# A decoder step on eight cores: gate tiles beside keys and values, late cache copies, one plain block, sums on GpSimd

## The chip, the cores and the metric

One Trainium2 chip runs the program on eight NeuronCores at once. Each core has TensorE (PE), VectorE (DVE), ScalarE (ACT), GpSimd (POOL), SyncE (SP, which here only issues DMAs) and 16 DMA engines. The metric is device time in microseconds (us) of the slowest core; a profile is one further execution of the same program, read on its slowest core.

## What is computed

One layer of a decoder for a prompt of 512 tokens and for eight single new tokens, model width 1024, everything in float32. After an RMS norm one wide projection gives the parts of three mixers and three gates. Mixer A is a gated causal convolution of width 3, mixer B stick-breaking attention with eight heads (the new tokens read 2048 old keys and values through a page table), mixer C windowed attention with three groups of four heads and a relative-position bias. Then merge, output projection and an MLP. In short:

```
xn = rmsnorm(h, g); parts = split(xn @ w_in)              # conv 3x512, stick 3x512, dilated 3x768, gates 3x1024
gate[i] = sigmoid(parts[9 + i] + b_gate[i])
y_a = (B * conv3(C * H, state)) @ w_a                     # conv_w, causal, 3 taps
y_b = stick_breaking(q, k, v, pages) @ w_b
y_c = combine(dilated_attention(q, k, v, windows, bias)) @ w_c
h  = h + (gate[0]*y_a + gate[1]*y_b + gate[2]*y_c) @ w_out
h  = h + square(relu(rmsnorm(h) @ w_up)) @ w_down;  y = rmsnorm(h)
```

Also returned are the new keys and values, the shifted window caches (old rows copied on) and the convolution's state.

## The kernel before

Each core owns 64 of the 512 prompt tokens (every eighth) and one new token; with one row of padding that makes `W` = 66 rows. Keys and values of all 512 tokens are made on every core, everything else for the core's own 66 rows.

**Tiles.** All weights come in 148 tiles of 128 x 1024 words (`TILES`, lines 59 to 99), always a pair (1 MB) by one DMA into a ring of 6 pairs (`ring`). SP issues the pairs in order; pair n is issued when tile 2(n-5) is done (`load_pair`, line 542), and between the pairs SP issues other loads and stores at written-down places, each behind the waits that stand ahead of it. A tile holds eight blocks of 128 x 128, four of 128 x 256 or two of 128 x 512. The order is: `sk`, `sq`; then tiles of keys and values (`sv`, `dk`, `dv`, over 512 tokens, long on PE) with tiles of own rows between them; the convolution `cc`, `ch`, `cb`; the gates `g0`, `g1`, `g2` (two chunks of four tiles each); the branch projections `c`, `a`, `b`; `out`, `up`, `down`.

**Split and plain.** A float32 product is made of three fast ones: ACT rounds the weights to a high part (`whi`, five buffers, `make_high`), DVE subtracts it from the weights for the low part (`rlow`, over the raw tile, `make_low`), and PE multiplies high by high, high by low and low by high. `is_whole` (line 118) names the blocks that PE multiplies plainly from the raw tile, as slower float32, without ACT or DVE. For most tiles these are the last two of eight blocks of rows (`WHOLE`), which then need an unsplit copy of the other operand (`xw`, `mixw`, `hg`); the last two blocks of `b`, and the last eighth of a chunk of `down`, are plain too.

**Order.** ACT, DVE and PE each walk through the steps u = 0 to 148 in program order. At step u, PE multiplies tile u, ACT makes the high part of a tile three ahead, DVE the low part of a tile three ahead, and DVE takes the chunk that ended with tile u-1 out of its bank. `STAGES` (lines 178 to 199) hangs the attention's pieces on steps: `sz`, `st`, `so` are logits, turned weights and sums of stick-breaking; `dz`, `do` the same for the new token, fed by POOL's gathers of cache pages; `lx`, `lt`, `lo`, `slo` the dilated attention; a name with `_` is what ACT or DVE does after PE. Half steps lie in the middle of a tile of keys or values.

**Convolution.** `cc` and `ch` are taken by ACT (low columns) and DVE; DVE multiplies the two, and by the squared inverse root of the norm (`conv_inputs`), sums three taps (`convolve`), then multiplies by `cb`. `split_conv` splits the sum for `a`: ACT the high part, DVE the low one. PE's first branch tile `c` waits for all three `bins_lo`.

**Gates.** DVE adds the bias (`brow`, loaded late by SP) into `gate_in`; ACT takes the `Tanh` one step later.

**Copies.** POOL copies the 14 pieces of the window caches from DRAM to DRAM (`copy_pieces`), each behind the tile whose number stands in the list; the six last pieces are those of 534 KB and 445 KB. The same queue issues the gathers (`chunk`).

Of the kernel before, what the change touches and what calls it, by code (L numbers as in the profile page):

```python
# [19 lines left out]
P = 128  # L20
# [51 lines left out]
for _kind, _own in (("sv", [("dq", 0, COLS, k) for k in range(0, KC, 2)]),  # L72
                    ("dk", [("dq", 1, REST, 0), ("dq", 1, REST, 4), ("dk", 1, REST, 0), ("dk", 1, REST, 4)]),
                    ("dv", [("dv", 1, REST, 0), ("dv", 1, REST, 4)])):
    for _i, _k in enumerate(range(0, KC, 2)):
        cut(_kind, 0, KC, row_blocks=(_k,))
        if _i < len(_own):
            _own_kind, _chunk, _width, _own_k = _own[_i]
            cut(_own_kind, _chunk, KC, _width, (_own_k,))
for _t in range(4):  # L80
    cut("cc", _t, KC, P)
    cut("ch", _t, KC, P)
for _t in range(4):
    cut("cb", _t, KC, P)
for _b in range(3):
    for _n in range(2):
        cut(f"g{_b}", _n, KC)
# [15 lines left out]
WARM_UP = 17  # L103
SQUARES = 4
# [8 lines left out]
WHOLE = (6, 7)  # L113
# [56 lines left out]
def on_scalar(key):  # L170
# [7 lines left out]
STAGES = [(6, "ks", 0), (7, "ks_", 0), (7, "ok", 0), (13, "ks", 1), (13, "ks_", 1), (21, "ks", 2), (21, "ks_", 2), (25, "ok", 1),  # L178
          (27, "ks", 3), (27, "ks_", 3)]
STAGES += [(STAT_STEP + 0.5, "stat", 0), (8, "tq", 0), (10.5, "dz", 0), (10, "sz", 0), (12.5, "dz", 1), (12, "sz", 1),  # L180
# [5 lines left out]
           (29, "do_", 0), (30, "dred", 0), (31, "dred_", 0)]  # L186
STAGES += [(30, "tdq", 0), (31, "tdq_", 0), (31, "tdq", 1), (32, "tdq_", 1), (32, "tdk", 0), (33, "tdk_", 0), (34, "dvs", 0), (35, "dvs_", 0)]
STAGES += [(41, "lx", 0), (42, "lx_", 0), (43, "lxe", 0), (43, "lx", 1), (44, "lx_", 1), (45, "ln", 0), (45, "lxe", 1), (46, "sl", 0),
           (47, "ln", 1), (47, "lt", 0), (48, "lt_", 0), (48, "sl_", 0), (49, "sle", 0), (49, "lt", 1), (50, "lt_", 1), (50, "sln", 0),
           (52, "slt", 0), (52, "lo", 0), (53, "slt_", 0), (53, "lo_", 0), (54, "slo", 0), (55, "slo_", 0), (56, "split_sb", 0),  # L190
           (58, "split_dil", 0)]
STAGES += [(LAST["ch", 3] + 1, "conv", 0), (LAST["cb", 1] + 2, "split_conv", 0)]
# [58 lines left out]
def decoder_step(nc, x, o):  # L251
    ctx = ExitStack()
    with ctx:
# [40 lines left out]
        later = place("later", [P, P])  # L294
        selhd = place("selhd", [GH, 2, P])
        maskb = place("maskb", [P, S], BF16)
        sbias = place("sbias", [GH, NG * (P + 1)])
        kwin = place("kwin", [P, NG, 2, P])
        pages = place("pages", [P, PAGES], I32)
        pagef = place("pagef", [P, PAGES])  # L300
# [10 lines left out]
        put("ahead_of_vwin", [P, 3 * D])  # L311
        vwin = put("vwin", [P, NG, 2 * P])
# [13 lines left out]
        tg = kv_of()("tg", [W, 3, D])  # L326
# [8 lines left out]
        convu, convy, convt = put("convu", [P, 4, 3, W]), put("convy", [P, 4, W]), put("convt", [P, 4, W])  # L335
        convv = put("convv", [P, 3 * W])
        brow = [put(f"brow{b}", [W, D]) for b in range(2)]
        put = slots_of()
        put("ahead_of_bias2", [P, 10 + 2 * KC, 2, W])
        brow.append(put("brow2", [W, D]))  # L340
# [4 lines left out]
        xsq, xacc, mask = put("xsq", [P, SQUARES, XW]), put("xacc", [P, OWN + XW]), put("mask", [P, S])  # L345
        put = stick_of()
# [4 lines left out]
        gate_in = put("gate_in", [W, 2, COLS])  # L351
# [23 lines left out]
        xvar, xscr = put("xvar", [P, NRS - RC]), put("xscr", [P, NRS - RC])  # L375
        put = lg_of()
# [37 lines left out]
        cvec_in, mask_in, pages_in, small_in, bias_in = (sem(n) for n in ("cvec_in", "mask_in", "pages_in", "small_in", "bias_in"))  # L414
# [12 lines left out]
        brow_in = [sem(f"brow_in{b}") for b in range(3)]  # L427
# [3 lines left out]
        act_done, dve_done = sem("act_done"), sem("dve_done")  # L431
# [4 lines left out]
        u_made, y_conv, cb_made = sem("u_made"), sem("y_conv"), sem("cb_made")  # L436
# [96 lines left out]

        def rows_of(e):

            return slice(HD * e, HD * e + HD)
# [4 lines left out]
        def _(sp):  # L541
# [23 lines left out]
            for n in range(2, NPAIR):  # L565
# [3 lines left out]
                if n == KV_END // 2 + RING + 1:  # L569
                    sp.wait_ge(tile_done, KV_END)  # L570
                    for b in range(2):
                        sp.dma_start(brow[b][:], x["bgate"][b]).then_inc(brow_in[b], 16)
                    sp.wait_ge(kv_used, 8)
                    sp.dma_start(xtok[:], x["xtok"]).then_inc(xtok_in, 16)
                    sp.dma_start(bias[:].rearrange("p a b -> p (a b)"), x["bias"]).then_inc(bias_in, 16)
                    sp.dma_start(vwin[:], x["vwin"]).then_inc(vwin_in, 16)
                if n == FIRST["out", 0] // 2 + RING:
                    await_taken(sp, "slo")
                    await_taken(sp, "lo")
                    sp.wait_ge(gate_made, 6)  # L580
# [16 lines left out]
                if n == LAST["ch", 3] // 2 + RING + 6:  # L597
                    sp.wait_ge(bins_lo, 1)
                    sp.wait_ge(conv_out, 32)
                    sp.dma_start(brow[2][:], x["bgate"][2]).then_inc(brow_in[2], 16)  # L600
# [10 lines left out]
        def _(pool):  # L611
# [20 lines left out]
            nc.gpsimd.tensor_copy(pads, qz[:].rearrange("p k q -> p (k q)")[:, 0:12 * 6].rearrange("p (k r w) -> p k r w", k=12, r=3)  # L632
# [3 lines left out]
            for m in (ident, identb):  # L636
                nc.gpsimd.affine_select(out=m[:], in_=m[:], compare_op=ALU.not_equal, fill=1.0, base=0,
                                        pattern=[[-1, P]], channel_multiplier=1).then_inc(consts_made, 1)
            copies = iter(COPIES)
# [29 lines left out]
        def _(act):  # L669
# [70 lines left out]
            for name, dst in (("later", later), ("selhd", selhd), ("sbias", sbias)):  # L740
                act.dma_start(dst[:], x[name]).then_inc(small_in, 16)
            act.dma_start(kwin[:], x["kwin"]).then_inc(kwin_in, 16)
# [149 lines left out]
            def gate(b, n):  # L892

                await_taken(act, (f"g{b}", n))
                if (b, n) == (0, 0):
                    act.wait_ge(v_out, 16)
# [95 lines left out]
        def _(dve):  # L992
# [139 lines left out]
            def take(chunk):  # L1132
# [782 lines left out]
```

## Time and profile before

| | us |
|---|---|
| time, median of 3 runs (lowest to highest) | 351.55 (351.26 to 352.53) |
| the profiled execution | 350.68 |
| its span on the slowest core | 348.9 |
| spans of the eight cores | 345.8 to 348.9 |
| PE busy, DVE busy | 336.5, 243.7 |
| ACT busy, POOL busy | 191.1, 46.9 |

The span runs from a core's first instruction to its last; the profiled execution's time has 1.8 us more. Busy times of matmuls have modelled ends that overlap, so PE's real pace is read from the starts of its instructions. DMA work is not in the engines' busy times. The mean granted clock of TensorE was 0.994 to 0.999 on the eight cores.

### The profile page before, as it was taken

To read this page: it belongs to the slowest core of one execution; us is meant where nothing else is said; L and a number is where in the kernel's file an instruction comes from. 1 tells how busy PE (TensorE), PEld (TensorE's weight loads), DVE (VectorE), ACT (ScalarE), POOL (GpSimd) and SP (SyncE) were. 2 spreads that over 40 slices of the span, in tenths; PEclk is the share of its full clock that TensorE was granted. 3 is DMA by queue.
4 is the path that set the end of the run, shared out by engine and by line. 5 is a ranking of instruction groups with operands and counts; after the bars stand their busy time and mean duration, and the time that the engine had idled before them with its cause. 6 is when DMAs were issued, how large, how long until landed. Compare 5 with 4: busy or idle time off the path is not lost.

```text
span 348.9 us, 4958 instructions; the slowest of 8 cores (345.8 to 348.9 us)
## 1 busy us (share of the span) xinstructions
PE 336.5 (96%) x1877; PEld 239.0 (69%) x1881; DVE 243.7 (70%) x330; ACT 191.1 (55%) x292; POOL 46.9 (13%) x62
## 2 busy tenths in 40 slices
PE   7799999999999999999999999989999999999993
PEld 7677667677989888899855654444545454656992
DVE  0689793458859662576989567897778776968662
ACT  2779543455474452454169555743566647766531
POOL 3007401437310273010000000000000000000000
PEclk9899999999999999999999999999999999999999
DMA  7999896786997579779999889999999999999931
GB/s 199 338 326 319 274 278 228 187 286 174 254 282 253 181 250 300 245 217 251 325 346 319 271 302 320 343 321 326 349 342 334 349 332 348 341 333 341 302 127 31
DMA packets 18365, 98.10 MB, mean 281 GB/s; under 512 B 2955, under 2 KB 3287, under 8 KB 9237
## 3 DMA queue, kind: packets, MB, share of 16 engines
q1 hardware_dynamic: 13973, 83.38, 72.7%
q0 software_dynamic: 3776, 13.89, 13.7%
q10 hardware_dynamic: 592, 0.51, 0.5%
q8 instruction: 15, 0.25, 0.3%
q14 instruction: 9, 0.07, 0.1%
HBM read 96.82 MB, written 6.44 MB: 296 GB/s over the span
## 4 chain that ended last, share of the span: by engine, by line
PE 82%; DVE 9%; issue 3%; ACT 3%; DMA 2%; DVEq 0%; ACTq 0%
PE bankM L1371 49%; PE bankB L1371 25%; DVE rlow L1001 4%; PE bankR L1371 3%; PE bankZ L1371 3%; DMA ring<-in_w_dram 2%; ACT whi L678 1%; PE bankB L1374 1%; PE bankR L1374 1%; DVE mtmp L1004 1%; DVE lg L1004 1%; DVE mix L1001 1%; DVE convt L1001 1%; DVE lstat L1262 1%; DVE convy L1001 0%
## 5 line engine op out<-in xcount | busy, mean ns | idle before, releaser
L1001 DVE TENSOR_TENSOR rlow<-ring,whi 128x1024 fp32r<-128x1024 f32 (+1 forms) x124 | 143.9, 1181 | 41.3 <-ACT whi L678 40.4
L678 ACT ACTIVATE whi<-ring 128x1024 fp32r<-128x1024 f32 (+1 forms) x124 | 122.1, 1018 | 34.4 <-DMA ring<-in_w_dram 23.4
L1371 PE MATMUL bankM<-whi,xm 128*66 128x512 f32 (+1 forms) x132 | 42.2, 383 | 0.0
L1371 PE MATMUL bankM<-whi,hids 128*66 128x256 f32 (+1 forms) x168 | 38.9, 324 | 0.0
L1371 PE MATMUL bankM<-whi,hgs 128*66 128x512 f32 x96 | 35.4, 422 | 0.1
L1371 PE MATMUL bankB<-xsh,whi 128*128 128x512 f32 (+1 forms) x64 | 25.4, 397 | 2.9 <-DVE xsl L1004 2.9
L1371 PE MATMUL bankM<-rlow,hids 128*66 128x256 f32 (+1 forms) x84 | 26.7, 318 | 0.0
L1371 PE MATMUL bankB<-whi,xsh 128*128 128x256 f32 (+1 forms) x72 | 26.3, 365 | 0.0
L1371 PEld LDWEIGHTS bankM<-whi,hids 128*66 128x66 f32 x168 | 21.9, 136 | 5.8 <-issue 0.6
L1371 PEld LDWEIGHTS bankM<-whi,xm 128*66 128x66 f32 x132 | 17.8, 136 | 11.8 <-issue 2.9
L1371 PE MATMUL bankB<-rlow,xsh 128*128 128x256 f32 (+1 forms) x72 | 24.8, 344 | 0.0
L1371 PE MATMUL bankB<-whi,xsl 128*128 128x256 f32 (+1 forms) x72 | 24.7, 344 | 0.0
L618 POOL DMA_INDIRECT kv<-in_kpool_dram,offs x16 | 18.1, 1131 | 46.1 <-DVE offs L1087 22.1
L1371 PE MATMUL bankB<-xsh,rlow 128*128 128x512 f32 (+1 forms) x64 | 24.2, 378 | 0.0
L1371 PE MATMUL bankB<-xsl,whi 128*128 128x512 f32 (+1 forms) x64 | 24.2, 378 | 0.0
L1371 PE MATMUL bankM<-rlow,xm 128*66 128x512 f32 (+1 forms) x66 | 23.8, 361 | 0.0
L1371 PE MATMUL bankM<-xm,whi 128*128 128x396 f32 (+1 forms) x72 | 21.1, 356 | 0.0
L618 POOL DMA_INDIRECT kv<-in_vpool_dram,offs x16 | 18.4, 1148 | 18.8 <-PE bankZ L1371 14.8
L1371 PEld LDWEIGHTS bankM<-whi,hgs 128*66 128x66 f32 x96 | 13.2, 137 | 10.6 <-issue 2.6
L1371 PE MATMUL bankM<-rlow,hgs 128*66 128x512 f32 x48 | 18.9, 393 | 0.0
L1371 PE MATMUL bankM<-ring,xw 128*66 128x512 f32 (+1 forms) x44 | 18.3, 537 | 0.0
L1371 PE MATMUL bankM<-xm,rlow 128*128 128x198 f32 (+1 forms) x72 | 17.6, 250 | 0.0
(267 smaller groups left out, 546.3 us busy)
## 6 DMA issues: line engine op xcount, KB each, us to landing
ring<-in_w_dram SPq DMA_DIRECT2D x71, 1024.0 KB, 7.7
ring<-in_w_dram SPq DMA_DIRECT2D x6, 512.0 KB, 8.9
xr<-in_x_dram SPq DMA_DIRECT2D x8, 257.0 KB, 10.0
out_win_k_dram<-in_win_k_dram POOLq DMA_DIRECT2D x3, 534.0 KB, 6.6
out_win_v_dram<-in_win_v_dram POOLq DMA_DIRECT2D x3, 534.0 KB, 8.1
brow<-in_bgate_dram SPq DMA_DIRECT2D x3, 264.0 KB
bias<-in_bias_dram SPq DMA_DIRECT2D x1, 704.0 KB, 16.5
out_win_k_dram<-in_win_k_dram POOLq DMA_DIRECT2D x1, 445.0 KB, 7.6
```

Source lines behind the costliest of these rows:

```text
L618: nc.gpsimd.indirect_dma_start(out=kv[:, n % 2, j, :], out_offset=None, in_=x["kpool" if n < 4 else "vpool"], in_offset=bass.IndirectOffse ...
L678: return nc.scalar.activation(out, in_, ACT.Copy, **kw)
L1001: return nc.vector.tensor_tensor(out, a, b, op)
L1004: return nc.vector.scalar_tensor_tensor(out, a, scalar, b, op0, op1)
L1262: nc.vector.tensor_reduce(lstat[:, jp, 0:1], lg[:, jp, :], AX.X, ALU.max, negate=True).then_inc(l_max, 1)
L1371: return nc.tensor.matmul(out, lhsT, rhs, start=start, stop=stop, **kw)
L1374: return nc.tensor.transpose(out, in_, ident[0:rows, 0:rows])
```

## The change

The gates' first sixteen tiles (`g0`, `g1`) move from behind the convolution to between the key and value tiles, two tiles of own rows after each tile of keys or values; the rest of `dq`, `dk` and `dv` follows, and all stages of the attention get new steps. `WHOLE` becomes one block instead of two, so a second block is split in all tiles that had two plain ones, and the last two blocks of `a` become plain, multiplied with `convy` itself. The gates' biases are loaded into the buffers in which the gates are made (`gates`, and `last_gate` for `g2`); the `Tanh` of `g0` and `g1` waits for steps 60 to 63. POOL multiplies the convolution's input by the squared root, sums the taps and multiplies by `cb`. Eleven of the fourteen cache copies go out behind later tiles, the last at tile 64. `kwin` is loaded by SP and not by ACT, as are `selhd` and `sbias`; `xtok`, `bias` and `vwin` stay on SP and come at another pair.

```diff
 REST = NG * GH * HD - COLS
-for _kind, _own in (("sv", [("dq", 0, COLS, k) for k in range(0, KC, 2)]),
-                    ("dk", [("dq", 1, REST, 0), ("dq", 1, REST, 4), ("dk", 1, REST, 0), ("dk", 1, REST, 4)]),
-                    ("dv", [("dv", 1, REST, 0), ("dv", 1, REST, 4)])):
+BESIDE = {"sv": (("dq", 0, COLS), ("g0", 0, COLS)), "dk": (("g0", 1, COLS), ("g1", 0, COLS)),
+          "dv": (("g1", 1, COLS), ("dq", 1, REST))}
+for _kind, _chunks in BESIDE.items():
+    _own = [(kind, chunk, width, k) for kind, chunk, width in _chunks for k in range(0, KC, KC * P // width)]
     for _i, _k in enumerate(range(0, KC, 2)):
         cut(_kind, 0, KC, row_blocks=(_k,))
-        if _i < len(_own):
-            _own_kind, _chunk, _width, _own_k = _own[_i]
+        for _own_kind, _chunk, _width, _own_k in _own[2 * _i:2 * _i + 2]:
             cut(_own_kind, _chunk, KC, _width, (_own_k,))
+for _kind in ("dk", "dv"):
+    cut(_kind, 1, KC, REST)
 for _t in range(4):
     cut("cc", _t, KC, P)
     cut("ch", _t, KC, P)
 for _t in range(4):
     cut("cb", _t, KC, P)
-for _b in range(3):
-    for _n in range(2):
-        cut(f"g{_b}", _n, KC)
+for _n in range(2):
+    cut("g2", _n, KC)
...
+GATE_BIAS_AT = 8
...
-WHOLE = (6, 7)
+WHOLE = (7,)
...
-    return kind == "b" and kc in (2, 3) or kind not in ("a", "b", "c") and kc in WHOLE
+    return kind in ("a", "b") and kc in (2, 3) or kind not in ("a", "b", "c") and kc in WHOLE
...
+STAGES += [(60 + _n, "gate", _n) for _n in range(4)]
+STAGES += [(LAST["cb", 1] + 3, "split_conv", 0)]
...
+                if n == GATE_BIAS_AT:
                     for b in range(2):
-                        sp.dma_start(brow[b][:], x["bgate"][b]).then_inc(brow_in[b], 16)
+                        sp.dma_start(gates[:, b, :], x["bgate"][b]).then_inc(gate_bias_in[b], 16)
+                if n == KV_END // 2 + 3:
                     sp.wait_ge(kv_used, 8)
                     sp.dma_start(xtok[:], x["xtok"]).then_inc(xtok_in, 16)
                     sp.dma_start(bias[:].rearrange("p a b -> p (a b)"), x["bias"]).then_inc(bias_in, 16)
+                    sp.dma_start(kwin[:], x["kwin"]).then_inc(kwin_in, 16)
                     sp.dma_start(vwin[:], x["vwin"]).then_inc(vwin_in, 16)
+                if n == KV_END // 2 + RING:
+                    sp.wait_ge(tile_done, KV_END)
+                    sp.dma_start(sbias[:], x["sbias"]).then_inc(sbias_in, 16)
+                    sp.dma_start(selhd[:], x["selhd"]).then_inc(selhd_in, 16)
+                    await_bank(sp, "sz3")
+                    sp.wait_ge(own_k_made, 1)
+                    sp.dma_start(last_gate[:], x["bgate"][2]).then_inc(gate_bias_in[2], 16)
...
+            def tt(out, a, b, op):
+                return nc.gpsimd.tensor_tensor(out, a, b, op)
+
+            def scale_conv_input(t):
+
+                pool.wait_ge(convv_used, t + 1)
+                u = convu[:, t].rearrange("p r w -> p (r w)")
+                link(tt(u, u, rs_square[:], ALU.mult))
+
+            def convolve():
+
+                for r in (1, 2):
+                    link(nc.gpsimd.tensor_copy(convu[:, :, r, OWN], st[:, :, 2 - r]))
+                link(nc.gpsimd.tensor_copy(conv_new[:], convu[:, :, 0, OWN - 1:OWN + 1]))
+                tt(convy[:], convu[:, :, 0, :], along(convw[:, 2, :], W), ALU.mult).then_inc(u_made, 1)
+                pool.wait_ge(u_made, 1)
+                for r in (1, 2):
+                    link(tt(convt[:], convu[:, :, r, :], along(convw[:, 2 - r, :], W), ALU.mult))
+                    link(tt(convy[:], convy[:], convt[:], ALU.add))
+
+            def gate_conv(n):
+
+                await_taken(pool, ("cb", n))
+                tiles = slice(2 * n, 2 * n + 2)
+                link(tt(convb[:, tiles], convb[:, tiles], over(rs_own, 2), ALU.mult))
+                tt(convy[:, tiles], convy[:, tiles], convb[:, tiles], ALU.mult).then_inc(cb_made, 1)
...
-            copy_pieces(11)
+            copy_pieces(12)
             chunk(3)
             chunk(4)
-            copy_pieces(15)
+            copy_pieces(18)
             chunk(5)
-            copy_pieces(17, 19, 21, 23)
+            copy_pieces(20)
             chunk(6)
             chunk(7)
-            copy_pieces(26, 28, 30, 32, 34)
+            copy_pieces(30, 36)
+            for t in range(4):
+                scale_conv_input(t)
+            copy_pieces(54)
+            convolve()
+            copy_pieces(56)
+            for n in range(2):
+                gate_conv(n)
+            copy_pieces(58, 60, 62, 64)
...
+                part = gate_columns(b, slice(COLS * n, COLS * n + COLS))
+                nc.scalar.activation(part, part, ACT.Tanh, scale=0.5).then_inc(gate_made, 1)
...
-                    if n == 0:
-                        dve.wait_ge(y_conv, 1)
-                    tiles = slice(2 * n, 2 * n + 2)
                     of_high, of_low = parts(await_chunk(dve, chunk), 2)
-                    dst = convt[:, tiles]
+                    dst = convb[:, 2 * n:2 * n + 2]
                     link(nc.vector.tensor_copy(dst, of_low))
                     tt(dst, dst, of_high, ALU.add).then_inc(taken(chunk), 1)
-                    await_taken(dve, chunk)
-                    link(tt(dst, dst, over(rs_own, 2), ALU.mult))
-                    tt(convy[:, tiles], convy[:, tiles], dst, ALU.mult).then_inc(cb_made, 1)
...
                     b = int(kind[1])
-                    dve.wait_ge(brow_in[b], 16)
-                    if b:
-                        dve.wait_ge(gate_made, 2 * b + n - 1)
-                    stt(gate_in[:, n, :], await_chunk(dve, chunk)[0:W, :], rs[0:W, RC + 5:RC + 6], brow[b][:, COLS * n:COLS * n + COLS],
-                        ALU.mult, ALU.add).then_inc(taken(chunk), 1)
+                    dve.wait_ge(gate_bias_in[b], 16)
+                    part = gate_columns(b, slice(COLS * n, COLS * n + COLS))
+                    stt(part, await_chunk(dve, chunk)[0:W, :], rs[0:W, RC + 5:RC + 6], part, ALU.mult, ALU.add).then_inc(taken(chunk), 1)
...
-                if kind == "b":
-                    return osb[:, kc, :]
+                if kind in ("a", "b"):
+                    return {"a": convy, "b": osb}[kind][:, kc, :]
```

## Rows read from the trace of the kernel before

**Rows 1.** Busy time of each engine over the span (share of the span, instructions).
```profile
PE 336.5 (96%) x1877; PEld 239.0 (69%) x1881; DVE 243.7 (70%) x330; ACT 191.1 (55%) x292; POOL 46.9 (13%) x62
```

**Rows 2.** Who waited for whom: us in total, times, longest; waits of TensorE.
```profile
PE bankM L1371 <- DVE mtmp L1004: 1.1, 1, 1.1
...
PE bankM L1371 <- DVE mixs L1004: 0.7, 1, 0.7
```

**Rows 3.** Chain that ended last, in order of time: start us, us, what.
```profile
193.26 3.45 PE bankB L1371 x24
...
199.94 1.77 PE bankB L1371 x16
...
287.19 0.25 PE bankB L1374 x4
287.43 5.89 PE bankM L1371 x22
...
299.72 43.28 PE bankM L1371 x264
```

**Rows 4.** Timeline of TensorE: start us, us, engine, line, operation, out<-in, shape, count.
```profile
146.65 0.37 PE L1371 MATMUL bankM<-xm,whi 128*128 128x396 f32 x1
...
146.95 0.85 PE L1371 MATMUL bankM<-xw,ring 128*128 128x198 f32 x4
147.64 0.28 PE L1374 MATMUL bankB<-ident,own_dq 66*128 66x66 f32 x2
...
164.69 0.31 PE L1371 MATMUL bankM<-xm,whi 128*128 128x132 f32 x1
...
166.48 0.31 PE L1371 MATMUL bankM<-xm,whi 128*128 128x132 f32 x1
...
217.43 0.79 PE L1371 MATMUL bankM<-whi,bins 128*66 128x512 f32 x1
...
286.10 0.63 PE L1371 MATMUL bankM<-whi,hgs 128*66 128x512 f32 x2
...
286.79 0.39 PE L1371 MATMUL bankM<-whi,hgs 128*66 128x512 f32 x1
```

**Rows 5.** Groups by line and shape, count | busy us, mean ns | idle before.
```profile
L1001 DVE TENSOR_TENSOR rlow<-ring,whi 128x1024 fp32r<-128x1024 f32 x109 | 130.4, 1220 | 36.3 <-ACT whi L678 35.7
...
L1001 DVE TENSOR_TENSOR rlow<-ring,whi 128x512 fp32r<-128x512 f32 x3 | 2.0, 677 | 0.0
...
L1001 DVE TENSOR_TENSOR convy<-convy,convt 128x264 f32<-128x264 f32 x2 | 0.9, 432 | 0.1
...
L897 ACT ACTIVATE tg<-gate_in 66x512 f32<-66x512 f32 x6 | 3.8, 629 | 8.0 <-DVE gate_in L1004 8.0
...
L649 POOL DMA_DIRECT2D out_win_v_dram<-in_win_v_dram x7 | 3.9, 554 | 18.0 <-PE bankB L1371 13.4 <-PE bankM L1371 4.7
...
L632 POOL CAST xm<-qz 128x72 fp32r<-128x72 f32 x1 | 0.2, 250 | 0.0
```

**Rows 6.** Stretches: length, busy us (instructions) by engine, TensorE's granted clock, DMA share, GB/s.
```profile
160.00:190.00 30.00, 29.26 (x183) 21.08 (x182) 26.76 (x47) 16.36 (x25) 0.00 (x0) 1.00 1.00 316
190.00:220.00 30.00, 30.00 (x137) 17.61 (x136) 20.75 (x30) 17.89 (x27) 0.00 (x0) 1.00 0.91 304
...
270.00:300.00 30.00, 30.00 (x128) 15.90 (x127) 22.47 (x26) 18.73 (x25) 0.00 (x0) 1.00 1.00 342
```

**Rows 7.** DMA queues from 99.0 to 105.5 us: packets, MB, share of 16 engines.
```profile
q0 software_dynamic: 213, 0.87, 52.6%
q1 hardware_dynamic: 108, 0.75, 49.4%
```

**Rows 8.** Timelines of ACT, DVE and TensorE at the end of the weight ring.
```profile
334.34 1.04 ACT L678 ACTIVATE whi<-ring 128x1024 fp32r<-128x1024 f32 x1
...
332.21 4.62 DVE L1001 TENSOR_TENSOR rlow<-ring,whi 128x1024 fp32r<-128x1024 f32 x4
...
341.10 1.89 PE L1371 MATMUL bankM<-ring,hidw 128*66 128x256 f32 x8
```

More of the change, by code:

```diff
@@ L293, in decoder_step @@
         ones = place("ones", [P, P])
[L294 to L300, printed above, removed]
+        gates = place("gates", [W, 2, D])
         offs = place("offs", [P, PAGES], I32)
@@ L310, in decoder_step @@
         put = pages_of()
-        put("ahead_of_vwin", [P, 3 * D])
-        vwin = put("vwin", [P, NG, 2 * P])
+        put("ahead_of_kwin", [P, D + 2 * LW])
+        kwin, vwin = put("kwin", [P, NG, 2, P]), put("vwin", [P, NG, 2 * P])
         slots_of = region(2 * KC * S)
@@ L325, in decoder_step @@
         kT, v, k1T, v1 = (put(n, [P, a, b]) for n, a, b in (("kT", 4, S), ("v", 4, S), ("k1T", 2, S), ("v1", 4, 2 * P)))
-        tg = kv_of()("tg", [W, 3, D])
+        last_gate = kv_of()("last_gate", [W, D])
         put = slots_of()
@@ L334, in decoder_step @@
         put("ahead", [P, 10 + 2 * KC, 2, W])
-        convu, convy, convt = put("convu", [P, 4, 3, W]), put("convy", [P, 4, W]), put("convt", [P, 4, W])
+        convy, convb = put("convy", [P, 4, W]), put("convb", [P, 4, W])
+        convu, convt = put("convu", [P, 4, 3, W]), put("convt", [P, 4, W])
         convv = put("convv", [P, 3 * W])
[L337 to L340, printed above, removed]
+        sbias, selhd = put("sbias", [GH, NG * (P + 1)]), put("selhd", [GH, 2, P])
         stick_of = region(4608)
@@ L375, in decoder_step @@
         xvar, xscr = put("xvar", [P, NRS - RC]), put("xscr", [P, NRS - RC])
+        later, maskb = put("later", [P, P]), put("maskb", [P, S], BF16)
         put = lg_of()
@@ L426, in decoder_step @@
         rs_made, gate_made, xtok_in, gfin_in = (sem(n) for n in ("rs_made", "gate_made", "xtok_in", "gfin_in"))
-        brow_in = [sem(f"brow_in{b}") for b in range(3)]
+        gate_bias_in = [sem(f"gate_bias_in{b}") for b in range(3)]
+        sbias_in, selhd_in = sem("sbias_in"), sem("selhd_in")
         xroot_made = sem("xroot_made")
@@ L532, in thrice, with gate_columns @@
             return ap.rearrange("p (r w) -> p r w", r=3)
+        def gate_columns(b, cols):
+            return gates[:, b, cols] if b < 2 else last_gate[:, cols]
         def rows_of(e):
@@ L739, in _ @@
             own_samples()
-            for name, dst in (("later", later), ("selhd", selhd), ("sbias", sbias)):
-                act.dma_start(dst[:], x[name]).then_inc(small_in, 16)
-            act.dma_start(kwin[:], x["kwin"]).then_inc(kwin_in, 16)
+            act.dma_start(later[:], x["later"]).then_inc(later_in, 16)
             def x_root(_):
@@ L894, in gate @@
                 await_taken(act, (f"g{b}", n))
-                if (b, n) == (0, 0):
-                    act.wait_ge(v_out, 16)
-                nc.scalar.activation(tg[:, b, COLS * n:COLS * n + COLS], gate_in[:, n, :], ACT.Tanh, scale=0.5).then_inc(gate_made, 1)
+                part = gate_columns(b, slice(COLS * n, COLS * n + COLS))
+                nc.scalar.activation(part, part, ACT.Tanh, scale=0.5).then_inc(gate_made, 1)
                 if (b, n) == (2, 1):
@@ L908, in mix_high @@
             def mix_high(n):
-                key, k = f"tm{n}", 4 - 2 * n
+                key, k = f"tm{n}", 4 - n
                 src = wide(await_bank(act, key), 4, W)
@@ L950, in _ @@
                           lt_=dilated_turned, lo_=dilated_out, slt_=sample_dilated_turned, split_sb=split_sb, split_dil=split_dil,
-                          split_conv=split_conv, tm_=mix_high, th_=h_high, tu_=hidden_high,
+                          split_conv=split_conv, gate=lambda i: gate(i // 2, i % 2), tm_=mix_high, th_=h_high, tu_=hidden_high,
                           hsq=lambda n: sum_squares(("out", n), hstat, hsq_made),
@@ L976, in _ @@
                     conv_low(kind, n)
-                elif gated[0:1] == "g":
-                    gate(int(gated[1]), gate_chunk)
+                elif gated == "g2":
+                    gate(2, gate_chunk)
                 for stage, n in PLAN_HALF[u] + PLAN[u]:
@@ L1164, in take @@
                     src = await_chunk(dve, chunk)[0:W, :]
-                    gate = tg[:, "abc".index(kind), cols]
+                    gate = gate_columns("abc".index(kind), cols)
                     dst = mix[:, cols] if kind == "c" else mtmp[:]
```

70 lines of the change are left out of this document (28 added, 42 removed), and 8 rows, old and new, of the table STAGES.

## The prediction

> **What bounds the kernel now.** I read the busy times first, then the chain of waits in order of time, then TensorE's timeline instruction by instruction, and last the DMA stretches. The busy line gives PE 96% [rows 1], but ends of matmuls are modelled, so this alone proves little. The chain settles it: the MLP stretches are unbroken PE, 5.89 us for one `up` chunk with 0.25 us of turning beside it, 43.28 us for all of `down` [rows 3]. From 160 to 190 us the chain runs over DVE, yet PE is busy 29.26 of 30.00 us there [rows 6]: DVE delivers late but hardly costs anything, 0.74 us. The waits of PE itself that are worth naming are 1.1 us for `mtmp` and 0.7 us for `mixs` in the merge [rows 2]. So the order is: PE's own work, then about 2.5 us of stalls. PE ends at 341.10 + 1.89 = 343.0 us, the span at 348.9.
>
> A second bound lies close behind. From 270 to 300 us the DMA engines are busy 1.00 at 342 GB/s [rows 6]. The last pair's first half is split by ACT from 334.34 on, as soon as it has landed, and by DVE until 332.21 + 4.62 = 336.83; PE needs it one tile (1.4 us) before 341.10, at 339.7 [rows 8]. The margin of the weight stream at the end is 2.9 us.
>
> **The change, part by part.**
>
> *One plain block of eight.* A split block of 512 columns is three multiplications; three follow each other in 286.79 - 286.10 = 0.69 us [rows 4]. An `up` chunk holds six split blocks and two plain ones, so a plain block costs (5.89 - 6 x 0.69) / 2 = 0.87 us [rows 3]. Each block that turns from plain to split saves 0.17 to 0.18 us of PE. With `WHOLE` cut to one, these are one in `sq`, one in `dq`, six in the gates, two in `out`, eight in `up`: 18; the four of `a` go the other way. Net 14 x 0.17 = 2.4 us. Three blocks of 256 columns save half each, 0.25 us together. In `cc` and `ch` a split block takes 146.95 - 146.65 = 0.30 and the two plain ones 147.64 - 146.95 = 0.69 [rows 4], 0.045 saved in each of 8 tiles: 0.4 us. For the four `cb` blocks I have no separate row: between a loss of 0.05 and a gain of 0.05 each, taken as nothing. PE work falls by 3.0 us, 2.0 of it ahead of the branch projections.
>
> What the split costs elsewhere: 0.68 us of DVE a block [rows 5], and the same columns on ACT, which is busy 55% against DVE's 70% [rows 1]. In `up`, DVE would have three subtractions of 1.22 and one of 0.68, 4.34 us, in a chunk of 5.89 + 0.25 - 0.17 = 5.97 us; that leaves 1.6 us for the chunk's two short operations, which fit if together they take no longer than one large subtraction, my estimate. So `up` stays with PE, and this edit costs nothing while that cover of about 0.4 us a chunk lasts; without it each chunk would lose what it gains, 8 x 0.17 = 1.4 us.
>
> *`a`'s last blocks plain.* PE pays 4 x 0.17 = 0.7 us (already in the net) and DVE is spared two subtractions of 1.22 just where PE waits 1.1 and 0.7 us for it [rows 2, 5]. Bounds of the gain are 0 and 1.8 us; I take 0.8, nearer the middle, since the wait for `mtmp` hangs on two subtractions in front and the one for `mixs` on ACT as well.
>
> *Convolution's sums on GpSimd.* DVE loses five operations of 0.43 us and eleven shorter ones [rows 5]; that takes away the 0.74 us of 160 to 190. POOL's price for them has no row. The lower bound is DVE's 0.43 us for 264 columns; the upper, from POOL's cast of 72 columns in 0.25 us, is 0.92 us for one operand and 1.84 for two [rows 5]. I take 0.9, the row of POOL's own engine, one operand's price. The chain after the last `ch` product is then three short copies at 0.25, five operations of 0.9, four half ones, and the issue of two cache copies at 0.55 that stand between them in POOL's queue: 8.2 us. What waits is ACT at step 60 (`split_conv`), and behind it ACT's high parts of tiles 64 on. Until then PE has four `cb` tiles of 166.48 - 164.69 = 1.79, `lo` 3.45, `slo` 1.77 and two gate tiles of 1.39: 15.2 us [rows 3, 4]. So 7 us to spare; cost nothing.
>
> *Sixteen gate tiles between key and value tiles.* The totals of PE and DMA stay. The added splits (1.22 on DVE for 1.39 of PE) fall in a stretch where key and value tiles give PE far more work than DVE has. I cost it at nothing; bounds are a loss of 1 us where a softplus chain and a subtraction collide and a gain of 1 us at the seam. `xtok`, `bias`, `kwin` and `vwin` now go out behind pair 24, in that stretch of slow PE tiles, where the ring can bear a late pair.
>
> *The waits and moved steps.* SP's new waits before `xtok` and `last_gate` (`kv_used`, `sz3`, `own_k_made`) have the ring's pairs 25 and 28 queued behind them, and with these PE's tiles 50 and 56; what they wait for is some tiles older than the pair just issued, so they pass. ACT now runs four `Tanh` at steps 60 to 63, with a table load, instead of one a chunk: four at 0.63 and four high parts at 1.04 make 6.7 us beside four `g2` tiles of 1.39 each, 5.6 [rows 5, 8]. ACT falls behind by 1.1 us and the table load, and its lead of three tiles, 4.2 us, covers that: nothing taken from 0 up to 2.5 us, the four `Tanh` in full.
>
> *Copies to tile 64.* This is the dangerous part. Five copies (three of 534 KB, two of 445, 2.55 MB) now follow tiles 56 to 64, and from tile 55 on the ring's loads are what the last third lives on. Price of a copy: from 99.0 to 105.5 us the engines were full, 0.75 MB of weights and 0.87 MB of copies went through [rows 7]; at 342 GB/s the weights take 2.2 us, so the copies took 4.3 us, 5 us a MB. Five copies: 12.6 us. Bounds: 7.5 us at 342 GB/s counted once, 15 us counted as read and write.
>
> When does this begin? PE starts `c` at 217.43 before [rows 4]; it gains 2.0 us of work and 0.7 of stall by then, so 214.7 after. Between tile 55 and `c` lie two `cb` tiles (3.6), eight `g2` tiles (eight blocks twice, 14 x 0.69 + 2 x 0.87 = 11.4), `lo` and `slo` (5.2) and under 1 us of turning: 21.2 us. Tile 55 ends at 193.5, and pair 33 is issued there. From then on 41 pairs of 1.05 MB at 342 GB/s take 125.8 us, the copies 12.6, `gfin` 0.8: the last byte comes at 332.7. The last pair's first half is some 1.5 us ahead of it and its landing, an estimate, as much behind its last byte. Then 334.34 to 336.83, 2.5 us, for the split [rows 8], one tile of 1.4 and the plain tile of 1.7: PE's end by DMA is 338.3.
>
> **The sum.** By PE: -3.0 work, -0.7 and -0.8 stalls, 343.0 becomes 338.5. By DMA: 338.3. Two bounds that meet leave no margin where there were 2.9 us, and each late pair is then paid by PE: between 0 and 2.9 us, I take 1.2. The change is -3.3 us. The profiled execution took 350.68 (348.9 of span and 1.8 around it), 0.9 below the median of the three runs, 351.55; a difference carries over, so 351.55 - 3.3 = 348.2 us.
>
> **The rivals.**
>
> *A, the forecast,* 348.2 (346.9 to 349.6): PE and the weight stream end together.
>
> *B, the copies stay hidden:* the DMA engines are only 0.91 busy from 190 to 220 us [rows 6], and if copies fit into such holes PE's 4.5 us are kept: 347.0 (down to 345.6 if all the stalls go). Against it: those holes come from the ring being full, and the copies start as it empties.
>
> *C, DMA becomes the bound.* From 160 to 190 us full engines moved only 316 GB/s [rows 6], with mixed transfers. At the middle of 316 and 342 a pair takes 3.19 us, 41 pairs 4.9 us more: PE ends at 343.2, no change, 351.7; at 316 throughout, 10.3 us more, 5.6 us slower than before. For it: the margin is 2.9 us already.
>
> *D, POOL is late.* DVE's subtraction and POOL's sums both read two operands from SBUF. If they take turns, each of the twelve POOL operations waits behind a 1.22 us subtraction, 14.6 us, and the chain of 8.2 becomes 22.8 against 15.2: `split_conv` holds ACT, the high parts of the next tiles come 7.6 us late, and -3.3 turns to +4.3: 355.9. It decides from 1.9 us per full POOL operation (7 x 1.9 + 1.85 = 15.2). For it: nothing in the trace shows POOL computing beside DVE. Against it: DVE's subtractions don't fill its time. The Trainium skill (SBUF — State Buffer, Who interferes with whom) speaks for D: a DVE instruction with two SBUF inputs and a GpSimd instruction that reads SBUF exclude each other, and the later one waits for the whole of the other. By that rule the turns are taken whenever two meet; no run here shows how often.
>
> **Chances.** A 0.42, B 0.25, C 0.19, D 0.14. About 0.5%, 1.8 us, is what a measurement can tell from no change: faster means under 349.8. A gives 0.40 of it and B 0.25; same takes 0.02 of A and 0.15 of C; slower 0.04 of C and D. That is 0.65, 0.17, 0.18. The range 345.7 to 352.0 holds A, B and most of C, 0.8.
>
> **What would show it.** An `up` chunk of 23 instead of 22 PE pieces in about 5.72 us shows the block price. PE's start of `c` near 214.7 shows the first part. Waits of ACT `whi` for `ring` in `down`, and a smaller margin before the last tile, show the stream's price; if ACT never waits there, B is right; if PE has gaps in `up` already, C. An idle ACT ahead of `bins<-convy`, released by POOL, shows D. Wrong altogether would be gaps of PE before tile 46, which I cost at nothing.

## The result, and the profile after

The changed kernel took 357.37 us (median of 4 runs, 356.90 to 358.25) against 351.99 for the kernel before beside it: 1.016 times as long, 95% interval 1.013 to 1.019. I had forecast 348.2, with a range up to 352.0. The prediction was wrong, in sign too.

The first lines, from the page of the kernel after: busy times, the shares of the chain that ended last, ACT's group of weight splits (count | busy us, mean ns | idle before), and the ring's loads (KB, us from issue to landing).

```profile
PE 337.0 (95%) x1898; PEld 242.5 (68%) x1898; DVE 251.4 (71%) x331; ACT 201.2 (57%) x308; POOL 63.9 (18%) x78
...
PE 80%; DMA 10%; DVE 6%; ACT 2%; issue 2%; DVEq 0%; ACTq 0%
...
L723 ACT ACTIVATE whi<-ring 128x1024 fp32r<-128x1024 f32 (+3 forms) x140 | 132.2, 982 | 49.4 <-DMA ring<-in_w_dram 45.1
...
ring<-in_w_dram SPq DMA_DIRECT2D x71, 1024.0 KB, 10.7
```

PE's busy time is that of [rows 1] to half a microsecond, in a span 6.4 us longer: PE waits. (This core also lost 3.1 us at half the clock from 197.5 us on, so its busy time does not show the saved work.) ACT stands idle 45.1 us for ring loads, and these take 10.7 us each from issue to landing. The chain of the slowest core (3) shows where (start us, us, what):

```profile
208.66 8.79 PE bankM L1389 x34
217.44 0.02 issue
217.46 16.11 DMA ring<-in_w_dram
...
292.27 5.69 PE bankM L1389 x23
...
324.29 13.04 DMA ring<-in_w_dram
```

Against [rows 3], an `up` chunk has 23 pieces in 5.69 us instead of 22 in 5.89. But at 217.46, where `c` begins, the chain changes from PE to a ring load of 16.11 us, and again to one of 13.04 in `down`. The stretches of the same core, to be held against [rows 6], show what the DMA engines did meanwhile (length; busy us of PE, PEld, DVE, ACT, POOL; granted clock, DMA share, GB/s):

```profile
160.00:190.00 30.00, 30.00 (x222) 28.19 (x221) 24.19 (x39) 17.54 (x38) 5.70 (x4) 1.00 0.80 255
190.00:220.00 30.00, 30.00 (x166) 22.71 (x166) 18.41 (x30) 18.80 (x32) 11.64 (x18) 0.89 0.87 227
270.00:300.00 30.00, 30.00 (x138) 17.16 (x137) 26.24 (x31) 21.48 (x31) 0.00 (x0) 1.00 1.00 345
```

From 160 to 190 us PE no longer stalls (30.00 for 29.26), and the engines that were full are 0.80 busy. That is not because copies left: of the 9.4 MB that were moved there before, only 0.19 MB were copies; other tiles stand in this stretch now, and SP's queue brings 7.6 MB instead of 9.2. From 190 to 220 us the engines move 227 GB/s where it was 304, copies included. What PE then waits for longest is DVE's `mtmp`, behind those late loads: 1.1 us in [rows 2], and on core 5 of after (us in total, times, longest):

```profile
PE bankM L1389 <- DVE mtmp L1046: 5.8, 1, 5.8
```

In some runs of several kernels below, and in most or all of `e1`, `e4` and `g3`, all cores of one die or of both ran at a lower granted clock; I give times and cores without that.

### The profile page after: what moved, and what is told of

It is laid out like the page before. It is cut to its first block, busy times and chain, and to the rows that moved or that the text cites. A ratio compares the mean times of both kernels' runs of the same rounds, so it can differ in the third digit from the quotient of the medians.

```text
span 355.3 us, 5049 instructions; the slowest of 8 cores (352.2 to 355.3 us)
## 1 busy us (share of the span) xinstructions
PE 337.0 (95%) x1898; PEld 242.5 (68%) x1898; DVE 251.4 (71%) x331; ACT 201.2 (57%) x308; POOL 63.9 (18%) x78
## 4 chain that ended last, share of the span: by engine, by line
PE 80%; DMA 10%; DVE 6%; ACT 2%; issue 2%; DVEq 0%; ACTq 0%
PE bankM L1389 45%; PE bankB L1389 26%; DMA ring<-in_w_dram 10%; PE bankR L1389 4%; DVE rlow L1043 3%; PE bankZ L1389 3%; PE bankB L1392 1%; ACT whi L723 1%; PE bankR L1392 1%; DVE h L1043 1%; DVE mix L1043 0%; DVE mtmp L1046 0%; ACT square L969 0%; ACT y L723 0%; DVE mixs L1046 0%
## 5 line engine op out<-in xcount | busy, mean ns | idle before, releaser
L1043 DVE TENSOR_TENSOR rlow<-ring,whi 128x1024 fp32r<-128x1024 f32 (+3 forms) x140 | 155.3, 1135 | 58.8 <-ACT whi L723 57.7
L723 ACT ACTIVATE whi<-ring 128x1024 fp32r<-128x1024 f32 (+3 forms) x140 | 132.2, 982 | 49.4 <-DMA ring<-in_w_dram 45.1
L1389 PE MATMUL bankM<-whi,xm 128*66 128x512 f32 (+1 forms) x154 | 47.9, 375 | 0.0
L1389 PE MATMUL bankM<-whi,hgs 128*66 128x512 f32 x112 | 39.9, 414 | 0.9 <-DVE hgs L1043 0.9
L621 POOL DMA_INDIRECT kv<-in_kpool_dram,offs x16 | 22.0, 1377 | 48.7 <-PE bankZ L1389 22.7
L1389 PEld LDWEIGHTS bankM<-whi,xm 128*66 128x66 f32 x154 | 20.9, 138 | 11.8 <-issue 1.8
L1389 PE MATMUL bankM<-rlow,xm 128*66 128x512 f32 (+1 forms) x77 | 27.9, 363 | 0.0
L1389 PE MATMUL bankM<-xm,whi 128*128 128x396 f32 (+1 forms) x84 | 24.3, 355 | 0.0
L1389 PE MATMUL bankM<-rlow,hgs 128*66 128x512 f32 x56 | 22.0, 393 | 0.0
L1389 PEld LDWEIGHTS bankB<-whi,xsh 128*128 128x128 f32 x72 | 14.6, 202 | 4.9 <-issue 2.6
## 6 DMA issues: line engine op xcount, KB each, us to landing
ring<-in_w_dram SPq DMA_DIRECT2D x71, 1024.0 KB, 10.7
ring<-in_w_dram SPq DMA_DIRECT2D x6, 512.0 KB, 12.9
```

Source lines behind the costliest of these rows:

```text
L621: nc.gpsimd.indirect_dma_start(out=kv[:, n % 2, j, :], out_offset=None, in_=x["kpool" if n < 4 else "vpool"], in_offset=bass.IndirectOffse ...
L723: return nc.scalar.activation(out, in_, ACT.Copy, **kw)
L1043: return nc.vector.tensor_tensor(out, a, b, op)
L1389: return nc.tensor.matmul(out, lhsT, rhs, start=start, stop=stop, **kw)
```

## The experiments

Two theories at first. **L**: the copies moved behind tile 54 starve the weight ring. **E**: the added splits and GpSimd's sums cost it, and the copies are hidden. A full-clock core, in what follows, is one whose granted clock stayed at 1.00 from tile 7 to the last tile. Of such cores (with a star: of one whose clock fell after a wait) I list how long the tiles took, from the counter that PE's last matmul of each tile raises (end of one tile to end of the other, us). By the order of the changed kernel the stages are the key-value stage, the convolution tiles, `lo` to the last gate tile, `c` to `b`, `out`, `up`, `down`. In before and `f4` the convolution is tiles 30 to 41 and all gate tiles come behind it, so against the other rows only the sum of their first three columns compares (169.9 us in before, 167.5 in after).

```
kernel, core               7-45  45-57  57-65  65-75  75-83  83-115  115-147   sum
before, 1                 130.5   27.7   11.7   16.0   13.3    49.4     46.3  294.9
after, 5 *                117.8   32.5   17.2   23.5   13.4    49.2     48.2  301.7
e1_copies_early, 3 *      117.8   40.6   17.2   15.4   13.0    48.8     46.3  299.2
e2_copies_spread, 3       117.8   32.5   17.2   15.4   13.0    48.8     46.3  291.0
e3_copies_left_out, 2     117.8   32.5   17.2   15.4   13.1    48.8     46.5  291.2
f1_two_groups, 7          117.8   32.5   17.2   15.4   13.1    48.8     46.3  291.1
f2_two_plain, 5           118.9   32.8   17.5   16.0   13.3    49.3     46.3  294.1
f4_before_one_plain, 4    129.7   28.8   11.3   16.0   13.5    49.1     46.4  294.8
g1_narrow_later, 4        117.8   32.5   17.2   15.4   13.0    48.8     46.3  291.1
g3_late_and_sparse, 6 *   117.8   32.5   17.2   15.4   13.7    61.1     49.5  307.2
```

After and f1 differ in where the last eight copies start, six of them behind tile 54 or later in after, and agree to 0.1 us up to tile 65. Then after loses 8.1 us in `c`, `a`, `b`, 0.3 in `out`, 0.4 in `up`, 1.9 in `down`: 10.6 us in all, before rounding.

**Where the copies go, or none at all.** The edits, all in GpSimd's program:

```
after  copy_pieces(30, 36)  sums  copy_pieces(54) ... copy_pieces(56) ... copy_pieces(58, 60, 62, 64)
e1     copy_pieces(30, 32, 34, 36, 38, 40, 42, 44), then all sums
e2     copy_pieces(28, 32, 36, 39, 42, 46), sums with copy_pieces(49), copy_pieces(52) among them
e3     copy_pieces(30, 36), then all sums; the last six copies left out
e4     (before)  copy_pieces(17, 19, 21) ... copy_pieces(54, 56, 58, 60, 62, 64)
```

> The changed kernel, but the last eight cache copies wait for tiles 30, 32, ..., 44 instead of 30, 36, 54, ..., 64, so that they lie in the key-value stage again. Theory L (late copies): six copies, 3.1 MB, hold up the weight stream between 195 and 225 us, and the 16.1 us that the chain stands on a ring load from 217.5 us is theirs. Then most of the loss goes: 348 to 351 us, the chain's share of ring loads back from 10% to 2 or 3%, TensorE's granted clock 1.00 from 20 to 340 us. The DMA engines were only 0.51 busy from 130 to 140 us and 0.70 from 175 to 195, some 10 us of room for 16 us of copies, so up to 2 us may be lost again before tile 46. Theory E (engines): the loss is in the added splits on ACT and DVE and the sums on GpSimd, 14.3 us of POOL instead of 8.2, and the copies are hidden as before. Then the time stays at 356 to 358.

357.06 us. The late waits are gone (15.4 from tile 65 to 75), but 8.1 us are lost in the convolution tiles instead. The chain of core 3 has the row, and the stretches around it on that core show PE waiting at full clock and then working at half:

```profile
148.73 22.01 DMA ring<-in_w_dram
```

```profile
160.00:172.00 12.00, 7.51 (x56) 7.27 (x54) 3.57 (x4) 4.19 (x10) 0.05 (x1) 1.00 0.99 247
172.00:179.00 7.00, 6.45 (x23) 6.48 (x24) 4.33 (x7) 3.28 (x7) 1.51 (x1) 0.51 1.00 288
```

So L missed the time by 6 us: it is not enough to put the copies early. The time lies in E's range, but not for E's reason: the loss moved with the copies. Eight of them within fourteen tiles, beside the 1.8 MB that SP sends there, starve the ring just as six late ones do.

> The changed kernel, but the last eight cache copies wait for tiles 28, 32, 36, 39, 42, 46, 49 and 52, three of them between the multiplications on GpSimd in the cc and ch tiles, where the DMA engines were 0.70 busy. Theory L: 347 to 350 us; if room in the DMA engines is all that counts, a little less than with the copies at tiles 30 to 44; if an early end of the copies counts, a little more. Theory E: 356 to 358 us, as the changed kernel.

350.90 us, 0.998 of before (0.996 to 1.001), 0.9 above the range of L. E falls: the whole change is there, and the loss is gone. Core 3 has no wait left (291.0), but core 0 needed 34.9 instead of 32.5 us from tile 45 to 57, with a ring load of 19.12 us on its chain from 150.01 on.

> The changed kernel without its last six copies (3.1 MB that waited for tiles 54 to 64): that part of the cache outputs isn't written. The rest is as in the changed kernel. Theory L: the weight stream ends 16 us earlier than 339.8, far ahead of PE, so PE alone sets the end, at 338.5 by my sum, 346 to 348 us in all; ACT waits for the ring next to nothing in down. Theory E: 355 to 357 us.

348.58 us, 0.991 of before (0.989 to 0.994), 0.6 above the range of L and far from E's. Six copies are thus worth 8.8 us of the 357.4.

> The kernel before, with its last six cache copies waiting for tiles 54, 56, ..., 64 instead of 23, 26, ..., 34, and nothing else of the change. Theory L: at 5 to 6.3 us a MB the copies put 15 to 19 us of DMA after 190 us, where the engines had 3 us of room and the weight stream 2.9 us of margin at the end; 9 to 13 us slower, 360 to 364 us. A stream that is ahead (the ring full at 195 us) can take off no more than one ring, some 3 us. Theory E: the copies cost nothing where they are, 351 to 353 us.

The cores took 360.0 to 365.8 us in the profiled run, where those of the kernel before beside it took 345.4 to 351.0: some 15 us more. With nothing of the change but late copies, it is worse than the change. L holds, at more than its price of 9 to 13 us.

**The other parts, with the copies out of the way.** `f1` is the changed kernel with `copy_pieces(26, 29, 31, 33, 46)`, 49, 51 and 53 between GpSimd's multiplications. `f2` and `f3` are `f1` with one part undone, `f4` is before with one part done:

```
f2, f4   WHOLE = (6, 7) and (7,), with k = 4 - 2 * n and k = 4 - n; in f2 the blocks 2 and 3 of a split again
f3       link(tt(u, u, rs_square[:], ALU.mult)), convolve() and the two products of cb back on nc.vector
```

> The changed kernel, but the last eight copies wait for tiles 26, 29, 31, 33 and 46, 49, 51, 53, so that none is issued between tiles 34 and 45, where 1.8 MB of token rows, bias and window tables go out behind pair 24. Theory L (a copy is free where the ring is full and the engines idle, and is paid wherever it meets other transfers): in the kernel with the copies spread evenly the chain stood 19 us on one ring load from 150 us, and some cores lost 2 to 4 us between tiles 41 and 49; that goes, and the time is 347 to 349.5 us, as with the copies left out (348.6). Rival: it is the slowest of eight cores that counts, and what holds the evenly spread kernel at 350.9 is the spread of starts and of granted clocks, not the copies; then 350 to 351.5.

349.41 us, 0.994 of before (0.992 to 0.996): faster than both kernels, and not to be told from the kernel without the copies, whose interval overlaps. The rival is partly right too: three of its eight cores in the profiled run fell to half the clock near 197 us, which the runs on the clock, below, take up.

> As the kernel with the copies at tiles 26 to 33 and 46 to 53, but two plain blocks of eight again and the last blocks of a split, as before the change. My block price says that TensorE's work grows by 3.0 us and that nothing else on the path changes, so 2.5 to 3.5 us more than with one plain block, an up chunk 22 instead of 23 pieces and 5.9 instead of 5.7 us. Rival: the added splits on DVE and ACT, 0.68 us a block, eat the gain, and the two kernels agree within 0.8 us.

350.35 us, 0.998 (0.995 to 1.000), so about 1 us more, less than expected, and the intervals overlap; but on full-clock cores 294.1 for 291.1, the 3.0 us. The time is that of the slowest of eight cores, and `f1` has more cores with a fallen clock than `f2` (three against one behind tile 45).

> As the kernel with the copies at tiles 26 to 33 and 46 to 53, but the convolution's sums on DVE again (four products of 198 columns, three short copies, five operations of 264 columns, four of 132), and none on GpSimd. If the sums on GpSimd are hidden and DVE had them nearly for nothing, the two agree within 0.8 us, with DVE's late deliveries of 160 to 190 us at most 0.7 us more here. Rival: DVE is what PE waits for between tiles 46 and 60, then 1 to 4 us more than with the sums on GpSimd. Rival: GpSimd and DVE hinder each other, then 1 to 3 us less.

352.20 us, 1.002 of before (1.000 to 1.003), 2.8 us more than `f1`: the first rival. DVE's lateness itself is the smaller part of it. On every core PE now stands 1.08 to 1.09 us ahead of the turned sample weights, and on every core the clock falls near that place; on cores 4 to 7 tiles 57 to 65 take 20.0 to 22.9 us instead of 17.2:

```profile
196.71 0.48 PE L1400 MATMUL bankB<-ident,slog 4*128 4x4 f32 x3 [1.09 <-DVE sself L1310]
```

```profile
185.00:197.00 12.00, 10.91 (x106) 0.99 0.99 264
197.00:204.00 7.00, 7.00 (x28) 0.50 0.71 259
```

(Core 4 of `f3`: a row of PE's timeline, then stretches with PE's busy time, granted clock, DMA share, GB/s.)

> The kernel before with one plain block of eight and nothing else (the last blocks of a stay split). By the block price TensorE's work falls by 18 x 0.17 + 0.25 + 0.4 = 3.7 us; 347.5 to 349 if nothing is late. Rival: the order of the gate tiles matters, since the gates stand in one row behind the convolution there and DVE now has 0.68 us more for each of their eight chunk ends, in a stage where it is 0.9 busy already; then 350 to 352 and PE waits for rlow between 160 and 217 us.

350.96 us, 0.999 (0.997 to 1.000). 3.7 us of work were to be spared and 0.1 arrives. The full-clock core saves 0.8 us up to tile 45, 0.3 from 57 to 65 and 0.9 in the later `up` chunks; it loses 1.1 in tiles 45 to 57, which are gate tiles here, 0.3 in `out` and 0.6 in the first two `up` chunks. The place in the gate tiles is the rival's, but PE waits there for DVE's `lg` and `slog` (1.3 and 1.0 us where before had 0.4 and 0.3), not for `rlow`. In this order the block edit does not pay. That moving the gate tiles alone makes it pay isn't shown, since `f4` also leaves the sums on DVE and the last blocks of `a` split.

**The clock at 197 us, the start, and sparse late copies.**

```
g1   (f1) (57, "slt"), (57, "lo"), (58, "slt_"), (58, "lo_"), (59, "slo"), (60, "slo_") two tiles later each, split_dil at step 64
g2   g1 with WARM_UP = 24 instead of 17
g3   (after) copy_pieces(54), convolve(), both products of cb, copy_pieces(62, 70, 78, 88, 98)
```

> As the kernel with the copies at tiles 26 to 33 and 46 to 53, but the turned sample weights (slt) and the dilated sums (lo, slo) run two tiles later, behind the first two g2 tiles instead of right behind the last cb tile. There three of eight cores dropped to half the granted clock at 196.6 to 197.3 us and lost 2.9 to 4.6 us between tiles 57 and 65 (20.2 and 21.8 us for 17.2), and with the sums on DVE, where PE stood 1.09 us ahead of slt, the cores did so in the profiled run one and all. Theory N (the pause ahead of slt behind a stretch of short products of 66 and 132 columns is what comes before the fall): with wide products of 512 columns in between there is no fall between 190 and 210 us, the undisturbed core stays at 291 us from tile 7 to the end, and the time falls to 347 to 348.5 us. Rival: the fall has nothing to do with that place, and comes a little later or as often; 349.5 to 350.5 us.

0.988 of before (0.983 to 0.993); before took 353.5 on this chip, `g1` 347.6 to 352.3. No core of the profiled run falls between 190 and 210 us. Core 4 of `f1` and core 4 of `g1`, in the same stretches:

```profile
185.00:197.00 12.00, 12.00 (x114) 1.00 0.97 261
197.00:204.00 7.00, 7.00 (x30) 0.52 0.94 339
```

```profile
185.00:197.00 12.00, 12.00 (x114) 1.00 0.98 245
197.00:204.00 7.00, 7.00 (x45) 1.00 0.99 331
```

This fits theory N as to the place: short products right behind short products come before the fall, and with two tiles of wide ones between them no core of `g1` or `g2` fell there. It is support and not proof, for with the stages ordered as in `f1` the profiled run of `e2` had no such fall either, and that of after one. N does not hold for the pause: in `f1` PE was busy 12.00 of 12.00 us ahead of the fall. Why only three of its cores fell stays open.

> As the kernel with slt, lo and slo two tiles later, and 24 instead of 17 products on constants before the first weights. In the profiled run before this the cores whose PE waited 2.7 to 3.1 us behind these products (core 0, core 4) ran their next 3.4 to 6.8 us at half the granted clock, the one that waited 1.1 us (core 1) did not. If that is the spread of starts (tile 7 at 44.3 to 49 us), seven more products close the wait, the slowest core starts 1.5 to 3 us earlier and the fastest up to 1 us later: 1 to 2 us less than without. Rival: the start is set by the arrival of the data alone; no difference, or up to 1 us more.

0.982 of before (0.978 to 0.986), 346.6 to 348.4 us: the fastest of all, though its interval overlaps that of `g1`. Seven cores of the profiled run had no fall at the start, against four in `g1`.

> The changed kernel, but the last five copies wait for tiles 62, 70, 78, 88 and 98 instead of 56, 58, 60, 62, 64 (the two gated products of the convolution no longer stand behind a copy in GpSimd's queue). Theory S (the sum: every MB copied after tile 55 moves the end of the weight stream, wherever it is): PE's end by DMA stays near 345, and the time at 354 to 357 us. Theory B (the burst: what costs is that 2.55 MB within 25 us leave the ring empty at c, while in up, where the DMA engines of the kernel without late copies are 0.92 busy, there is room): 349 to 352 us.

1.039 of before (1.034 to 1.045), some 14 us more: worse than the change, and outside both theories. B falls altogether. S has the direction, with too small a price: in `up`, where nothing is idle, the chain of core 6 has a wait behind nearly every copy,

```profile
224.20 14.75 DMA ring<-in_w_dram
...
248.08 16.06 DMA ring<-in_w_dram
...
273.64 15.54 DMA ring<-in_w_dram
```

and its sum is 307.2 us for 291.1: 16.1 us for the 2.55 MB behind the first late copy, 6.3 us a MB, with 3.4 us at half the clock among them.

## Why the prediction was wrong, point by point

**The step that failed: the end of the weight stream.** I let the stream run unbroken at 342 GB/s from pair 33 on and put the last byte at 332.7 us: 12.6 of copies in it, so 320.1 without them. The last weight packet of `f1`, which has no late copies, ends at 328.6 us (core 1), 329.1 (core 5) and 328.9 (core 7). That is at least 8.5 us behind my sum, for the same 41 pairs. Counted from the end of tile 55 it is more, since these cores got there some 3 us before my 193.5 (core 5 at 190.9): 11.5 to 11.9 us. With the late copies the last weight packet ends at 340.8 (core 5 of after) and 340.2 (core 7), 11.7 and 11.3 us later than in `f1`. So 12.6 was near the price of the copies, but it is made up otherwise (next part), so that is partly luck; the stream under them was the mis-sized term. From the end of tile 55 to the last weight packet, core 5 of `f1` and then of after moved (190.9 to 329.1 and 191.0 to 340.8 us):

```profile
DMA packets 6592, 44.32 MB, mean 321 GB/s; under 512 B 897, under 2 KB 897, under 8 KB 1483
```

```profile
DMA packets 7086, 46.45 MB, mean 310 GB/s; under 512 B 971, under 2 KB 971, under 8 KB 2084
```

That is 321 and 310 GB/s where I had 342. In `f1` it is also 1 MB more than my 41 pairs and `gfin`, for the pair before them was still on its way. The largest part of the gap lies at the start, as the stretches of core 5 of `f1` show (PE's busy time, granted clock, DMA share, GB/s): 242 GB/s for 17 us is 5.0 us lost against 342.

```profile
195.00:212.00 17.00, 17.00 (x91) 1.00 0.71 242
212.00:225.00 13.00, 13.00 (x50) 1.00 0.98 348
225.00:232.00 7.00, 7.00 (x31) 1.00 1.00 322
```

With the ring full, the engines rest while PE works through slow tiles; a stream that stands cannot be counted from its issue. The 5.6 us from the last byte to PE's end that I used make 346 us of 340.2 to 340.8, and PE ended at 346.1 and 346.6 on cores 7 and 5 of after. The same sum on the kernel before would have warned me: 46.3 MB from 193.5 us at 342 GB/s end at 328.9, and its last weight packet ended at 335.1. I had [rows 8] at hand and did not try the sum on a case with a known answer. I also took 1.2 us, at most 2.9, as what late pairs would cost PE, at the end of the stream; it was 10.6, and 8.1 of it came at once in `c`, `a`, `b`.

The same stretches of after, core 5, show what the missing margin does: PE waits, and then works at half the clock.

```profile
195.00:212.00 17.00, 17.00 (x92) 1.00 0.94 261
212.00:225.00 13.00, 9.33 (x33) 0.99 0.97 216
225.00:232.00 7.00, 4.86 (x13) 0.53 1.00 328
```

**What the copies do to the weights.** The DMA view from 200 to 225 us, core 5 of after and then core 5 of `f1` (queue: packets, MB, share of 16 engines; the ring's loads: KB, us to landing), in the form of [rows 7]:

```profile
q1 hardware_dynamic: 623, 3.28, 54.5%
q0 software_dynamic: 526, 2.54, 41.2%
...
ring<-in_w_dram SPq DMA_DIRECT2D x7, 1024.0 KB, 18.4
```

```profile
q1 hardware_dynamic: 1143, 7.02, 78.8%
...
ring<-in_w_dram SPq DMA_DIRECT2D x8, 1024.0 KB, 6.8
```

The copies take 41.2% of 25 us, 10.3 us for 2.54 MB. Beside them a MB of weights takes 54.5% of 25 / 3.28 = 4.15 us instead of 2.81, 4.4 us for the 3.28 MB. Against that stand 4.2 us in which the engines of `f1` rest and those of after don't. So the ring gets 3.74 MB less in that time, 10.5 us at its own pace, about what PE loses (10.6).

**PE's work: right.** Net 3.0 us was forecast; `f2` and `f1` differ by 3.0. But it is spread otherwise: `up` gave 0.5 instead of 1.4, because its first two chunks together grew (12.9 for 12.3 us) while each later chunk saved 0.2, and `c` to `b` gave 0.6 where I had 0.1. The stall of 0.7 us from 160 to 190 went. With all stalls I had 4.5 us less for PE alone; on full-clock cores it was 3.8 (294.9 to 291.1).

**PE's start of `c`:** I said 2.7 us earlier. From tile 7 to tile 65 before took 169.9 us, after 167.5: 2.4 earlier at full clock; on the slowest, the clock at 197 us took it back.

**Gate tiles at nothing:** ahead of tile 46 PE has one gap that the kernel before hasn't, 0.6 us for ACT's `osb` near 98 us on core 5. A kernel with these tiles alone put back was not run; in `f4`, without them and without the sums on GpSimd, the block edit yields 0.1. Moved, they left the convolution's short products next to `lo`, and there the clock fell on some cores. I hadn't looked at what stands beside what for the clock.

**Rivals.** C named the right bound, DMA, and at 316 GB/s throughout it had 5.6 us more, where 5.4 were measured. But its reason (a slower rate all the way) is not what happened, since from 270 to 300 us the stream runs at 345 GB/s, and of its sign, gaps of PE in `up`, there is 0.4 us: that its number came so near is luck. B is refuted by `e3` and the chain. D's delay did not come: the last section shows its mechanism, but the chain of GpSimd's sums took 10.5 us on core 0 (188.37 to 198.91; I had 8.2) where 15.2 were free, and ACT's `bins<-convy`, at 203.74, had no idle time of ACT ahead of it. I gave C, which stood closest, 0.19, and the forecast 0.42; with a margin of zero on paper and an untried sum behind it, this was too sure.

## What to carry to other kernels

Before a sum of transfers is used for a forecast, run it over the kernel whose end is known; if it comes out early by more than the margin at stake, the margin isn't there. In these runs a background copy cost next to nothing only where the loads ahead were done and the engines idle, and spread over such places; in a full stream it cost its own time and slowed its neighbours. With eight cores the slowest counts, so a stage that lets the clock fall on some cores takes back what the others gain.

## What the hardware showed that I had not expected

**GpSimd and DVE take turns.** Timelines of core 0 of after, POOL and then DVE (start us, us):

```profile
189.72 1.49 POOL L650 TENSOR_TENSOR convy<-convu,cvec 128x264 f32<-128x264 f32 x1
191.28 0.63 POOL L650 TENSOR_TENSOR convt<-convu,cvec 128x264 f32<-128x264 f32 x1
191.99 1.68 POOL L650 TENSOR_TENSOR convy<-convy,convt 128x264 f32<-128x264 f32 x1
```

```profile
189.46 1.26 DVE L1043 TENSOR_TENSOR rlow<-ring,whi 128x1024 fp32r<-128x1024 f32 x1 [0.74 <-ACT whi L723]
...
191.84 1.22 DVE L1043 TENSOR_TENSOR rlow<-ring,whi 128x1024 fp32r<-128x1024 f32 x1
```

A product of 264 columns takes POOL 0.63 us where no subtraction of DVE's `rlow` runs. Where one began just before, a product took 1.49 us and a sum 1.68: they end 0.49 and 0.61 us after it. DVE's subtraction keeps about its 1.22 (1.26 and 1.22 here). The Trainium skill (SBUF — State Buffer, Who interferes with whom) calls the port pair that the two engines share an exclusive lock, and the trace agrees.

**The clock at 1.2 GHz in mid-kernel.** On three cores of `f1` half the clock was granted for 6.8 to 10.3 us, with no idle PE ahead of it: products of 66 and 132 columns stand there, and `lo`, with 128, follows. After a wait on the ring it falls too (0.53 from 225 to 232 us in after). The kernel before has no fall between 14 us and PE's end on any core.
